# Chunk and state products issued inside the next projection

## The edit

A projection can now be issued in two halves of 8 slices. In the heads, what was issued behind block b (`head_step`, now `beside`) is issued between the halves of block b+1; the last transposes into tokens of v go between the halves of the first head's first block. The updates of the sampled tokens' states are placed one block earlier (blocks 0 to 18 of a head, before 1 to 19), and their products with them. The third output transpose of a head is placed at block 21 (before 23), and the copies out of the transposes move to blocks 10, 18 and 22 (before 9, 17 and 23). In the prologue VectorE's scans get two `lo` among them, before one, and the loops over the q, k and v blocks are unrolled on TensorE.

```diff
-        S_BLOCK = [1 + 5 * (m // 4) + m % 4 for m in range(M)]
-        OS_BLOCK = [5 * b + 5 for b in range(M // 4)]
+        S_BLOCK = [5 * (m // 4) + m % 4 for m in range(M)]
+        OS_BLOCK = [5 * b + 4 for b in range(M // 4)]
...
-                        if b == at + 3:
+                        if b == at + (4 if c < 2 else 2):
                             out_turned(i, c)
...
+            lo(B_Q + 5)
             for m in range(H * KD):
                 if m == H * KD // 2:
-                    lo(B_Q + 5)
+                    lo(B_Q + 6)
...
-            with dve.Fori(0, 3) as i:
-                for b in range(4):
-                    lo(B_Q + 4 + b + 2, i, 4)
+            for n0 in range(B_Q + 7, B_V + 2):
+                lo(n0)
...
-            def project(n0, i=0, L=0, parts_from=None):
-                pe.wait_ge(lo_done, n0 + 1 + i * L)
-                if n0:
-                    pe.wait_ge(acc_read, ONE + n0 - 1 + i * L)
+            def project(n0, ks=range(KT), parts_from=None):
+                if 0 in ks:
+                    pe.wait_ge(lo_done, n0 + 1)
+                    if n0:
+                        pe.wait_ge(acc_read, ONE + n0 - 1)
                 out = bank[ACC + n0 % 2][:, 0:T]
-                for k in range(KT):
+                for k in ks:
...
-                ins.then_inc(mm_done, 1)
+                if KT - 1 in ks:
+                    ins.then_inc(mm_done, 1)
...
-            def head_step(i, b):
-                project(B_SIX + i * SIX_PER_HEAD + b)
+            FIRST, REST = range(0, KT // 2), range(KT // 2, KT)
+
+            def beside(i, b):
                 for c in (0, 1):
...
-                for c, at in ((0, 9), (1, 17), (2, 23)):
+                for c, at in ((0, 9), (1, 17), (2, 21)):
...
             for i in range(H):
                 for b in range(SIX_PER_HEAD):
-                    head_step(i, b)
+                    n0 = B_SIX + i * SIX_PER_HEAD + b
+                    project(n0, FIRST)
+                    if n0 == B_SIX:
+                        to_tokens(n0 - 1)
+                    elif b:
+                        beside(i, b - 1)
+                    project(n0, REST)
```

More of the change, by code:

```diff
@@ L1513, in _ @@
                    start=True, stop=True).then_inc(la_mm, 1)
[L1514 to L1518, removed]
+            for n0 in range(B_Q + 1, B_V):
+                project(n0)
             pe.wait_ge(la_ev, H * KD)
             project(B_V)
[L1521 to L1528, removed]
-            def head_step(i, b):
-                project(B_SIX + i * SIX_PER_HEAD + b)
+            for n0 in range(B_V + 1, B_SIX):
+                project(n0)
+                to_tokens(n0 - 1)
+            FIRST, REST = range(0, KT // 2), range(KT // 2, KT)
+            def beside(i, b):
                 for c in (0, 1):
```

## What the kernel has to compute

```
h = rmsnorm(x, norm1_g)
q, k, v, r, alr, cb, cc, cx, ga, gb = split(h @ w_in)
loga = log_sigmoid(alr @ w_alpha_up + b_alpha) / 16
# per head (4 heads, DK 256, DV 512), S_t = diag(a_t) S_{t-1} + k_t^T v_t, o_t = q_t S_t
o, new_state = gla_chunked(q, k, v, loga, state)      # one matrix state for each sequence
y_a = silu(r) * rmsnorm(o, gla_norm_g)
y_b = cb * short_conv(cc * cx)
m = sigmoid(ga) * y_a + sigmoid(gb) * y_b
x = x + m @ w_out
x = x + peer(rmsnorm(x, norm2_g))   # 8 heads x 16 experts a token, rows gathered from two tables
y = rmsnorm(x, norm_f_g)
```

## The kernel as it stood

| what | before |
|---|---|
| time, median of 3 | 2394.87 us |
| the profiled execution's own time | 2394.96 us |
| its span in the trace | 2392.9 us |
| TensorE busy with matmul | 1798.2 us (75%) |
| VectorE busy | 1601.2 us (67%) |
| ScalarE busy | 598.1 us (25%) |
| GpSimd busy | 930.4 us (39%) |
| DMA | 777.24 MB, mean 325 GB/s |

### Profiler output for the unedited kernel

The page is one execution under the profiler, slowest core; times in us unless marked ns, Lnnn a source line. Parts: engine busy times, 40 slices in busy tenths (PEclk is TensorE's granted clock), DMA queues, the critical chain, the costliest instruction groups (busy, mean ns, idle before and its releaser), DMA issues.

```text
span 2392.9 us, 23881 instructions
## 1 busy us (share of the span) xinstructions
PE 1798.2 (75%) x9151; PEld 1275.9 (53%) x9151; DVE 1601.2 (67%) x2021; ACT 598.1 (25%) x869; POOL 930.4 (39%) x729
## 2 busy tenths in 40 slices
PE   7999999999999999986756565655564455755654
PEld 5999889899899899874422222222221121112221
DVE  4544455646555554386778887879887787687765
ACT  4433554645545543301100000100010010010000
POOL 0000111110111100062655666657656666567662
PEclk9999999999999999998887768778767678887677
DMA  6665787878877767599999999999999999999997
GB/s 185 172 173 165 217 245 234 238 221 232 238 229 218 231 197 188 157 394 378 420 421 422 422 422 421 422 422 395 422 422 422 422 421 422 422 406 413 422 422 301
DMA packets 424341, 777.24 MB, mean 325 GB/s; under 512 B 14024, under 2 KB 344288, under 8 KB 355568
## 3 DMA queue, kind: packets, MB, share of 16 engines
q0 software_dynamic: 89168, 597.86, 60.9%
q1 hardware_dynamic: 333792, 175.71, 27.2%
q10 hardware_dynamic: 1272, 2.18, 0.2%
HBM read 754.51 MB, written 21.25 MB: 324 GB/s over the span
## 4 chain that ended last, share of the span: by engine, by line
PE 46%; DMA 30%; DVE 8%; POOL 8%; issue 5%; ACT 3%; another core or an unknown queue 1%; ACTq 0%; DVEq 0%; POOLq 0%; SPq 0%
DMA ring<-in_expert_v,idx_all 29%; PE bank L1476 11%; PE bank L1477 10%; PE bank L1478 10%; PE bank L1656 8%; POOL ring L640 8%; PE bank L1633 2%; DVE x_tok L1310 2%; DVE ring L1292 2%; ACT w_hi L671 1%; DMA ring<-in_expert_v,idx_s 1%; PE bank L1576 1%; PE bank L1557 1%; PE bank L1462 1%
## 5 line engine op out<-in xcount | busy, mean ns | idle before, releaser
L1656 PE MATMUL bank<-ring,diag 128*128 128x512 f32 x1000 | 670.8, 833 | 489.9 <-DMA ring<-in_expert_v,idx_all 427.0
L1292 DVE CUSTOM_DVE_ANT_0 ring<-ring,xn_tok 128x2048 f32<-128x2048 f32 x256 | 583.6, 2290 | 239.7 <-DMA ring<-in_expert_u,idx_all 232.2
L1656 PEld LDWEIGHTS bank<-ring,diag 128*128 128x128 f32 x1000 | 259.2, 272 | 893.9 <-issue 824.3
L1476 PE MATMUL bank<-act_hi,w_hi 128*128 128x264 f32 x2304 | 663.7, 288 | 1.5 <-DVE w_lo L984 1.5
L1477 PE MATMUL bank<-act_lo,w_hi 128*128 128x264 f32 x2304 | 654.3, 284 | 0.0
L1478 PE MATMUL bank<-act_hi,w_lo 128*128 128x264 f32 x2304 | 653.6, 284 | 0.0
L984 DVE TENSOR_TENSOR w_lo<-raw,w_hi 128x2048 fp32r<-128x2048 f32 x144 | 330.2, 2293 | 347.1 <-ACT w_hi L671 346.7
L640 POOL DMA_INDIRECT ring<-in_expert_u,idx_all x256 | 429.7, 1679 | 287.2 <-DVE g_all L1286 106.5
L640 POOL DMA_INDIRECT ring<-in_expert_v,idx_all x256 | 376.4, 1470 | 299.5 <-PE bank L1656 227.8
L1476 PEld LDWEIGHTS bank<-act_hi,w_hi 128*128 128x128 f32 x2304 | 435.1, 189 | 20.7 <-issue 18.3
L1477 PEld LDWEIGHTS bank<-act_lo,w_hi 128*128 128x128 f32 x2304 | 435.7, 189 | 1.0 <-issue 1.0
(11 more groups left out here) (230 smaller groups left out, 1161.8 us busy)
## 6 DMA issues: line engine op xcount, KB each, us to landing
raw<-in_w_in SPq DMA_DIRECT2D x129, 1024.0 KB, 6.6
s_ring<-in_state_gla POOLq DMA_DIRECT2D x64, 256.0 KB, 6.1
out<-s_ring POOLq DMA_DIRECT2D x64, 256.0 KB, 5.9
raw<-in_w_out SPq DMA_DIRECT2D x16, 1024.0 KB, 6.2
raw<-in_w_query SPq DMA_DIRECT2D x9, 1024.0 KB, 28.2
v_row<-v_samples POOLq DMA_DIRECT2D x32, 256.0 KB, 6.2
xslot<-in_w_query SPq DMA_DIRECT2D x7, 1024.0 KB, 10.5
ring<-in_expert_u,idx_all POOLq DMA_INDIRECT x256, 13.9
```

The source lines that it names most:

```text
L1292: v.tensor_tensor_reduce(ring[k][:], ring[k][:], xn_tok[:, b // PH, :], 1.0, 0.0, ALU.mult, ALU.add, w_all[:, b * TOPK + s:b * TOPK + s + ...
L1476: mm(out, hi_, act_hi[:, k, :], start=(k == 0), stop=False)
L1656: ins = mm(bank[sum_bank(t) + j][:], diag[nth % N_DIAG][:], ring[k][:, j * 512:(j + 1) * 512], start=first, stop=final)
```

## Forecast, written ahead of the run

TensorE was taken to bound the heads, so only its pauses could be won: -13.5 - 1.7 - 1.5 + 0.6 = -16.1 us, giving 2379 us (2373 to 2388), with chance 0.87 of faster by over 0.2%.

## Timing with the edit

Change in run time: +0.56%.

| what | after |
|---|---|
| time, median of 4 | 2409.82 us (2408.08 to 2411.20) |
| before, same comparison, median of 4 | 2395.12 us |
| ratio to before, 95% interval | 1.0056, 1.0041 to 1.0071 |
| the profiled execution's own time | 2409.87 us |
| its span in the trace | 2407.8 us (before 2392.9) |

The change made the kernel slower by 14.7 us. The whole difference is there when the heads end: the first product of the merged output projection starts at 890.9 us, before at 876.1 us. What lies behind (queries, gathers, experts) only starts later.

A forecast was written before the change was run, and what follows sets the result against it.

The forecast's parts named there:

- TensorE sets the pace in the heads: In one head TensorE is busy 154.13 of 157.50 us; only its pauses can be won, 13.5 us for four heads.
- come about 3 us later against what they wait for: Heads: state-update and decayed-key products moved behind half the next projection lose waits of 9.7 and 3.8 us, -13.5 us.
- the waits for the last tokens of v and for the low weights of the prologue: Covered by half a projection (-1.7 us) and by the earlier subtraction in the prologue (-1.5 us).
- the wait for mT at the end of the heads: Wait of 1.6 us stays and grows by some 0.6 us, as transposes filling part of it are done earlier.
- also come one block earlier: Heads: state updates of the sampled tokens placed a block earlier, helping their 9.7 us of waits go entirely.
- the forecast 3.4: TensorE's pauses in one head, about 3.4 us, all to be won; 13.5 us for four heads.
- The strongest way to the other side: Heads: VectorE's other work delays the weight split past the next projection's start, 0.2 us on 96 blocks, about 2398 us.

## Afterwards

### Why the prediction was wrong

The forecast was 16.1 us less; measured were 14.7 us more. The main cause: the change moves the third output transposes of each head from behind block 23 into the middle of block 22, to a point where their input is not yet scaled. TensorE stands still for 4.9 us in each of four heads, and behind each pause it runs for some 5 us at the lower clock. With these transposes put back by one block, and all else as changed, the kernel took 2382.50 us instead of 2409.82 us. Filling the pause with other products, which kept the clock up, took 2402.02 us, so that of the 27.3 us about 19.5 are the pause and 7.8 the clock. In the kernel before, the same transposes asked for right behind block 21, with nothing else changed, made it 41.4 us slower (2435.98 us beside 2394.55).

The steps of the prediction, one by one:

- That TensorE sets the pace in the heads, and that only its pauses can be won there: right. With the transposes put back, the second head has no pause left, and a head's length is 153.7 us, before 157.5 us.
- That the products moved behind half of the next projection "come about 3 us later against what they wait for": this step failed, as it was taken to cover all that moved. It holds for the chunk products and the state products, and their waits, 9.7 and 3.8 us, went entirely. The third transposes were moved the other way, one and a half blocks earlier, and the prediction has no term for them. It summed the waits that stood in the trace, and this one did not stand there, because before, the transposes came 3.7 us after the scaled output was ready. The two times could be read from the trace of before: the scaling ended at 399.6 us (its start row below plus 0.69 us), the transposes ran at 403.29 us, and block 21 had ended at 391.9 us, where ScalarE's next weight split starts. The new place, half a block or 2.9 us behind that (24 products at 0.12 us), lies about 4.8 us ahead of the scaling's end; the pause measured 4.9 us.

The rows for this from the timeline of the kernel before (start, length, what, and what ended the idle time before it):

```profile
391.89 1.92 ACT L671 ACTIVATE w_hi<-raw 128x2048 fp32r<-128x2048 f32 x1 [4.22 <-PE bank L1478]
398.93 0.69 ACT L774 ACTIVATE o_sb<-bank,gss 128x512 f32<-128x512 f32 x1 [4.76 <-DVE gss L1131]
```
```profile
403.29 0.60 PE L1566 MATMUL bank<-ident,o_sb 128*128 128x128 f32 x4
```

- That the waits for the last tokens of v and for the low weights of the prologue (the part ahead of the heads), 1.7 and 1.5 us, go: right, both are gone.
- That the wait for mT at the end of the heads stays and grows by 0.6 us: near, it grew from 1.6 to 2.0 us.
- That the state updates "also come one block earlier", counted as nothing but a gain: this is a second step that failed: it cost 5.2 us in the first head, of which the later heads gave back 1.2. Also with the third transposes put back the kernel gained only 12.1 us (2394.55 to 2382.50), not 16.1. The starts of the same weight splits on ScalarE in the two traces show where it is lost (us):

| weight split of ScalarE | before | transposes put back | earlier by |
|---|---|---|---|
| as the heads begin | 243.40 | 242.27 | 1.13 |
| behind block 0 of the first head | 252.43 | 249.53 | 2.90 |
| the next one | 258.23 | 260.29 | -2.06 |
| behind block 21 of the first head | 391.89 | 390.49 | 1.40 |
| of the second | 549.36 | 544.19 | 5.17 |
| of the third | 706.84 | 697.90 | 8.94 |
| of the fourth | 864.30 | 851.61 | 12.69 |

Each later head gains 3.8 us, a little more than the forecast 3.4. Up to block 21 of the first head the forecast had 6.6 us (1.5 + 1.7 + 3.4), and only 1.4 came. There the first state update now stands at block 0, while the tokens of v that it needs go out through memory and come back. The chain of waits of the changed kernel shows it, with the two instructions that waited:

```profile
247.63 5.54 DMA v_samples<-v_tok
253.46 6.13 DMA v_row<-v_samples
260.24 1.90 ACT w_hi L671
```
```profile
259.61 0.72 ACT L827 ACTIVATE kv_even<-v_row,qk 128x512 f32<-128x512 f32 x1 [6.02 <-DMA v_row<-v_samples]
264.51 0.39 PE L1476 MATMUL bank<-act_hi,w_hi 128*128 128x264 f32 x1 [3.24 <-DVE w_lo L984]
```

ScalarE stands still 6.0 us for that load, its next weight split starts only at 260.24 us, and TensorE waits 3.2 us for the low weights. With the transposes put back this wait is 3.5 us, and the granted clock is below 1.00 behind it (length; PE, PEld, DVE, ACT, POOL busy; granted clock, DMA share, GB/s):

```profile
264.40:267.50 3.10, 2.94 (x17) 2.94 (x18) 1.08 (x3) 3.10 (x9) 0.00 (x0) 0.69 0.98 280
267.50:271.00 3.50, 3.50 (x25) 3.50 (x25) 2.45 (x3) 3.42 (x4) 0.54 (x1) 0.79 1.05 310
```

By these clocks the two stretches cost about 1.7 us (my estimate: 3.10 x 0.31 + 3.50 x 0.21), which with the 3.5 us makes the 5.2 us that are missing in the first head. That the loss lies there is read from the traces; that it would go if the first update were put back is argued, as no run did that.

- The strongest way to the other side was named as the weight split falling behind in all 96 blocks. It did not happen: apart from the first head, no projection of the heads waits for its weights (two waits, 3.2 and 0.4 us, which began with the load for the first state update).

### What to carry to other kernels

When work is moved forward on an engine, look up when each of its inputs is ready, also those that nobody waits for yet: a list of waits tells what can be won, not what can be lost, since a dependency with 3.7 us to spare has no row in it. Trace the input back through the engines that run in program order; here a 0.15 us reciprocal sat behind about 5 us of unrelated work, and moving it forward was as good as moving its consumer back (2383.64 and 2382.50 us). A pause of TensorE costs more than its own length if the clock falls behind it.

### What the runs showed of the hardware

Behind a pause of 4.9 us TensorE's granted clock was 0.51 to 0.62 over the next 5.5 us, and 0.50 over 4.6 us behind one of 7.8 us; waits of up to 1.5 us in the heads left it at 1.00 in the kernel before. In between it was not always the same: at the first head's pause for its weights the clock stayed at 1.00 behind 3.24 us in the changed kernel, and in one execution each of three variants of it it was 0.64, 0.50 and 0.69 over the 3.0 or 3.1 us behind 3.29, 3.38 and 3.46 us. The Trainium skill (TensorE: Matmul & The Clock Gate, section "HAM oscillation — how this bites in real kernels") tells the same of a kernel whose products wait for DMA in every tile: each wait is followed by products at the low clock. These traces agree (0.51 to 0.62 behind 4.9 us). With the pause filled by other products the granted clock was 1.00 in it and behind it, so it fell because TensorE stood still.

Interrupting an accumulation half way with f32 products into other banks showed no cost of its own: with such cuts in every block, and no pause, the second head took 153.7 us at a granted clock of 1.00, and before, with whole projections, TensorE was busy for 154.1 of the 157.5 us of a head.
